# A three-block loop written out, with the next block's transposes between output matmuls and each block's router inside the next block's head loop

## The diff under test

The loop over the three blocks is written out in every engine's program, so waits are on constants, and code is left away where a block does not need it (the third block's work for a fourth; the copies that keep or drop a state after the first block). Two pieces of work are put elsewhere:

- The next block's 24 transposes go between the output matmuls: eight behind each tile of column group 1. The order on DVE and ACT follows: DVE interleaves the first norm with the additions of group 0, hT's low parts with those of group 1.
- A block's router goes into the head loop of the next block: half a tile's transposes (four) behind items 8, 10, 14, 16, 20 and 22 in bank 7, ACT's copy one item later, the tile's eight router matmuls behind items 12, 18 and 24, the bias one item later. h2T shrinks to one tile. ACT issues the stores of XR and H in steps 1, 2 and 3 of the next head loop. The loads of XR and H move from weight group W_Z to W_Z+2.
- The third block's router stands behind its output product, tile by tile, with a buffer h2E.

```diff
+        ROUTE_AT = (8, 10, 14, 16, 20, 22)
...
-            with sp.Fori(0, SUPER) as s:
-                for r in range(AHEAD, NP_SB + AHEAD):
-                    if r == PIECE0[W_Z]:
+            for s in range(SUPER):
+                for r in range(AHEAD, NP_SB + (AHEAD if s + 1 < SUPER else 0)):
+                    if r == PIECE0[W_Z + 2]:
...
+            def store2(j, s):
+                act.wait_ge(n2_h, tot(s, TPS, j + 1))
+                act.dma_start(x2_dram[bass.ds((s * TPS + j) * P, P)], XR[j][:]).then_inc(x2_st[j], 16)
+                act.dma_start(h2_dram[bass.ds((s * TPS + j) * P, P)], H[j][:]).then_inc(h2_st[j], 16)
...
+                    if s and i - 1 in ROUTE_AT:
+
+                        k = ROUTE_AT.index(i - 1)
+                        act.wait_ge(n2_tr, tot(s - 1, 2 * TPS, k + 1))
+                        act.wait_ge(log_mm, tot(s - 1, TPS, k // 2))
+                        act.activation(h2T[:, k % 2 * 512:(k % 2 + 1) * 512], ps[:, B_G, :], ACT.Copy).then_inc(n2_cp, 1)
+                    if s and i in (1, 2, 3):
+                        store2(i - 1, s - 1)
...
+                if s + 1 < SUPER:
+                    for j in range(TPS):
+                        hT_evac(j, s + 1)
+                    for _ in split_hi(0, s + 1):
+                        pass
+                    square2(0, s)
+                    square2(1, s)
+                    for _ in split_hi(1, s + 1):
+                        pass
+                    square2(2, s)
...
                 for j in range(TPS):
+                    add_x2(0, j, s)
+                    if more:
+                        norm1(j, s + 1)
+                for _ in split_lo(W_OUT + 2, s):
                     pass
                 for j in range(TPS):
+                    add_x2(1, j, s)
+                    if more:
+                        hT_lo_part(j, s + 1)
+                if more:
+                    for _ in split_lo(0, s + 1):
+                        pass
+                for j in range(TPS):
+                    add_x2(2, j, s)
+                    if not more:
+                        norm2(j, s)
+                if more:
+                    for _ in split_lo(1, s + 1):
+                        pass
+                    for j in range(TPS):
+                        norm2(j, s)
...
-                pe.wait_ge(log_add, s * TPS + SEED)
+                if s:
+                    pe.wait_ge(x2_add, SEED + s * 3 * TPS)
...
+                    if s and i in ROUTE_AT:
+                        k = ROUTE_AT.index(i)
+                        if k == 0:
+                            pe.wait_ge(dec_e, s * 3 + (SEED + 3))
+                        route_transposes(k, s - 1)
+                    if s and i - 2 in ROUTE_AT[1::2]:
+                        j = ROUTE_AT.index(i - 2) // 2
+                        route_logits(j, s - 1, h2T, B_G, 0)
...
                         out_chunks(j, DC - 1 if o < 2 else 0, DC).then_inc(out_mm, 1)
-
-                for j in range(TPS):
-                    pe.wait_ge(n1_h, s * TPS + (TPS + j + 1))
-                    transposes(j, H[j]).then_inc(n1_tr, 1)
...
+                        if n == 1 and s + 1 < SUPER:
+                            pe.wait_ge(n1_h, s * TPS + (TPS + j + 1))
+                            transposes(j, H[j]).then_inc(n1_tr, 1)
...
+            last_transposes(0)
+            pe.wait_ge(x2_add, SEED + SUPER * 3 * TPS)
+            route_logits(0, last, h2E[:, 0:D], 0, 0)
+            last_transposes(1)
+            route_logits(1, last, h2E[:, D:2 * D], 1, 0)
+            last_transposes(2)
+            pe.wait_ge(log_add, SEED + last * TPS + 1)
+            route_logits(2, last, h2E[:, 2 * D:3 * D], 0, 0)
```

More of the change, by code:

```diff
@@ L181, in build @@
         oT_end = place[0]
-        h2T = at("h2T", [P, TPS * D])
+        h2E = at("h2E", [P, TPS * D])
+        place[0] = oT_end
+        h2T = at("h2T", [P, D])
         place[0] = oT_end
@@ L450, in _ @@
             sp.wait_ge(fin_st, 16)
[L451 removed]
+            sp.wait_ge(raw_st, 16 * 2)
         @block.scalar
@@ L596, in _ @@
                 act.wait_ge(mT_lo, tot(s, DC, DC))
-                for j in range(TPS):
-                    rms_sum(j, s + 1, False)
+                if s + 1 < SUPER:
+                    for j in range(TPS):
+                        rms_sum(j, s + 1, False)
                 for _ in split_hi(W_OUT + 2, s):
                     pass
[L601 to L623, removed]
+                if s + 1 < SUPER:
+                    for j in range(TPS):
[7 more added lines that the diff above has]
+                    square2(2, s)
+            last = SUPER - 1
+            for j in range(TPS):
+                square2(j, last)
+            for j in range(TPS):
+                for g in range(2):
+                    act.wait_ge(n2_tr, tot(last, 2 * TPS, 2 * j + g + 1))
+                    act.activation(h2E[:, j * D + g * 512:j * D + (g + 1) * 512], ps[:, GB[j] + g, :], ACT.Copy)\
+                       .then_inc(n2_cp, 1)
+                store2(j, last)
         @block.gpsimd
@@ L648, in _ @@
             pool.wait_ge(g_scaled, 3)
-            with pool.Fori(0, SUPER) as s:
-                pool.sem_clear(pool_step)
-                step[0] = 0
+            for s in range(SUPER):
                 for i in range(ITEMS + 4):
@@ L742, in _, with norm2, add_x2, add_logits @@
             vec.wait_ge(g_scaled, 3)
-            with vec.Fori(0, SUPER) as s:
-                vec.sem_clear(vec_step)
-                step[0] = 0
+            step[0] = 2
+            def norm2(j, s):
+                vec.wait_ge(n2_rstd, tot(s, TPS, j + 1))
+                vec.wait_ge(n1_tr, SEED + min(s + 1, SUPER - 1) * TPS + j + 1)
+                vec.wait_ge(n2_tr, SEED + s * 2 * TPS)
+                vec.wait_ge(h2_st[j], s * 16 + 16)
+                vec.scalar_tensor_tensor(H[j][:], XR[j][:], rn[:, 3 + j:4 + j], gffn[:], ALU.mult, ALU.mult)\
+                   .then_inc(n2_h, 1)
+            def add_x2(n, j, s):
+                c0, cn = OUT_COLS[n]
+                vec.wait_ge(out_mm, s * 3 * TPS + (SEED + n * TPS + j + 1))
+                vec.wait_ge(xr_in[j], s * 16 + 16)
+                vec.tensor_tensor(XR[j][:, c0:c0 + cn], XR[j][:, c0:c0 + cn],
+                                  ps[:, (n * TPS + j) % 2, 0:cn], ALU.add).then_inc(x2_add, 1)
+            def add_logits(j, s, bank, c0):
+                vec.wait_ge(log_mm, tot(s, TPS, j + 1))
+                vec.tensor_tensor(logits[:, s * TPS + j, 0:36], ps[:, bank, c0:c0 + 36], rb[:], ALU.add)\
+                   .then_inc(log_add, 1)
+            for s in range(SUPER):
                 splits = split_lo(W_HEAD + 1, s)
@@ L970, in _ @@
                 pe.sem_inc(sm_, SEED)
-            for sm_ in (*x2_st, *h2_st, raw_st):
+            for sm_ in (*x2_st, *h2_st):
                 pe.sem_inc(sm_, 16)
@@ L1041, in _ @@
                             elif c == 0:
-                                st = RAW[:, h % HEADS, :] if j == 0 else SW[:, k % 4, 0, :]
+                                st = RAW[:, h % HEADS, :] if s == 0 and j == 0 else SW[:, k % 4, 0, :]
                             else:
```

122 lines of the change are left out of this document (56 added, 66 removed).

## The computation

```python
h = rmsnorm(x, g_mix)
rq, rk, rv, rg, gq, gk, gv, gg, glr, z_ret, z_gla = split(h @ w_in)
m = sigmoid(z_ret) * (retention(h) @ w_br_ret) + sigmoid(z_gla) * (gla(h) @ w_br_gla)
x = x + m @ w_out
h2 = rmsnorm(x, g_ffn)
lg, le = h2 @ w_router_group + b, h2 @ w_router_expert + b    # 4 groups, 32 experts
x = x + sum over 2 chosen experts of gate * ((silu(h2 @ w_gate[e]) * (h2 @ w_up[e])) @ w_down[e])
y = rmsnorm(x, g_final)
```

## The kernel as it stood

| | us |
|---|---|
| median of 3 runs | 1683.41 (1682.82 to 1687.01) |
| the profiled execution, first to last instruction (its span) | 1681.4 |
| outside the span, to the median | 2.0 |
| PE busy | 1519.8 (90%) |
| DVE busy | 1050.2 (62%) |
| ACT busy | 880.8 (52%) |
| mixer, three blocks | 0 to 972 |
| sorting | 972 to 1029 |
| experts and last norm | 1029 to 1681 |

### One profiled run, no edit

The page is one execution under the profiler, slowest core; times in us unless marked ns, Lnnn a source line. Parts: engine busy times, 40 slices in busy tenths (PEclk is TensorE's granted clock), DMA queues, the critical chain, the costliest instruction groups (busy, mean ns, idle before and its releaser), DMA issues. The chain is left out here.

```text
span 1681.4 us, 25555 instructions
## 1 busy us (share of the span) xinstructions
PE 1519.8 (90%) x8198; PEld 1272.6 (76%) x8198; DVE 1050.2 (62%) x1523; ACT 880.8 (52%) x1187; POOL 352.3 (21%) x492
## 2 busy tenths in 40 slices
PE   6999999999999998999999923999999999999980
PEld 5888899988889998888899912666766666666660
DVE  4665444536644443565444543888988888888863
ACT  4644433355444334644433313777777777777752
POOL 1212111002221110112121022223222222322223
PEclk9999999889999997999999856999999999999995
DMA  6224343322334333224333255999999999999966
GB/s 223 76 89 165 104 139 124 109 96 87 104 141 150 114 101 140 85 83 163 116 113 127 76 178 192 383 374 372 375 382 374 376 378 380 377 373 379 382 214 234
DMA packets 72849, 355.14 MB, mean 211 GB/s; under 512 B 10881, under 2 KB 11154, under 8 KB 48034
## 3 DMA queue, kind: packets, MB, share of 16 engines
q1 hardware_dynamic: 58562, 313.72, 50.6%
q0 software_dynamic: 9824, 25.28, 6.4%
q10 hardware_dynamic: 4368, 14.94, 2.3%
HBM read 326.09 MB, written 28.28 MB: 211 GB/s over the span
## 5 line engine op out<-in xcount | busy, mean ns | idle before, releaser
L1169 DVE TENSOR_TENSOR wlo<-est,whi 128x2048 fp32r<-128x2048 f32 x193 | 440.4, 2290 | 110.9 <-ACT whi L1165 84.1
L1165 ACT ACTIVATE whi<-est 128x2048 fp32r<-128x2048 f32 x193 | 368.4, 1916 | 146.4 <-DMA est<-wexp 104.5
L718 DVE TENSOR_TENSOR w<-stage,w 128x1024 fp32r<-128x1024 f32 x175 | 224.3, 1309 | 79.9 <-ACT w L482 78.1
L482 ACT ACTIVATE w<-stage 128x1024 fp32r<-128x1024 f32 x175 | 178.5, 1054 | 126.4 <-PE ps L959 116.4
L1524 PE MATMUL ps<-whi,xT 128*96 128x512 f32 x512 | 205.6, 401 | 21.7 <-DVE xT L1474 21.7
L1526 PE MATMUL ps<-whi,xT 128*96 128x512 f32 x512 | 203.5, 398 | 0.0
L1525 PE MATMUL ps<-wlo,xT 128*96 128x512 f32 x512 | 202.6, 396 | 0.0
L957 PE MATMUL ps<-w,hT 128*128 128x384 f32 x576 | 199.1, 346 | 0.0
L959 PE MATMUL ps<-w,hT 128*128 128x384 f32 x576 | 193.0, 335 | 0.0
L958 PE MATMUL ps<-w,hT 128*128 128x384 f32 x576 | 192.8, 335 | 0.0
L957 PE MATMUL ps<-hT,w 128*128 128x384 f32 x408 | 141.4, 347 | 8.5 <-issue 5.0
(11 more groups left out here) (214 smaller groups left out, 2754.1 us busy)
## 6 DMA issues: line engine op xcount, KB each, us to landing
est<-wexp SPq DMA_DIRECT2D x193, 1024.0 KB, 13.1
stage<-wmix SPq DMA_DIRECT2D x175, 512.0 KB, 4.2
H<-x_all SPq DMA_DIRECT2D x12, 512.0 KB, 8.2
XR<-x_all SPq DMA_DIRECT2D x9, 512.0 KB, 6.0
x_scratch<-XR ACTq DMA_DIRECT2D x9, 512.0 KB, 5.4
h_scratch<-H ACTq DMA_DIRECT2D x9, 512.0 KB, 6.2
cx<-x_scratch SPq DMA_DIRECT2D x9, 512.0 KB, 7.0
y_all<-co ACTq DMA_DIRECT2D x9, 512.0 KB, 6.2
```

The lines of the kernel that those rows point to most:

```text
L482: act.activation(whl[w % 2][0][:, q * PIECE:(q + 1) * PIECE], stage[r % STAGE][:], ACT.Copy)\
L718: vec.tensor_tensor(whl[w % 2][1][o], stage[r % STAGE][:], whl[w % 2][0][o].bitcast(F32), ALU.subtract).then_inc(w_lo, 1)
L1165: act.activation(whi[q][:], est[q][:], ACT.Copy).then_inc(e_hi[q], 1)
L1169: vec.tensor_tensor(wlo[q][:], est[q][:], whi[q][:].bitcast(F32), ALU.subtract).then_inc(e_lo[q], 1)
```

## Expected

PE was taken to bound the mixer, leaving 82.3 us at boundaries and tail; transposes 2 x 3.3, boundaries 2 x 5.1, router 2 x 8.2 and tail 20.3 make 53.5, so 1683.4 - 28.8 = 1654.6 us, range 1644 to 1668.

## Timing with the edit

Change in run time: -1.7%.

The changed kernel takes 1655.95 us (median; 1655.35 to 1657.79) beside 1683.56 us for the kernel before: a ratio of 0.9831, with an interval of 0.9817 to 0.9845. That is 27.6 us faster; the prediction said 28.8, and 1654.6 us. The profiled execution has a span of 1653.7 us, against 1681.4.

The account below looks back on a forecast made before the run.

Parts of the forecast that it names:

- What bounds the kernel: Mixer: PE is full inside blocks, so only 82.3 us between output products and what follows them can be reached.
- the signs named as showing the forecast wrong: PE waiting for ACT in a head loop's first four items, a clock dip in a head loop, expert stage length changed.
- Transposes, 3.3 us each time: Between output matmuls: 24 transposes cost 2.78 us at full clock plus some 0.5 for ways in and out; bounds 2.8 and 5.9.
- Boundary, 5.1 us: Between blocks: one wait and glr at full clock remain, so head 0 starts 5.1 us after the last output matmul.
- The cover: At a boundary: glr hides head 0's weight splitting, done 4.65 us after the output product, inside 5.1 us.
- the rival's 15: At two boundaries: late head 0 weights or hT idle PE 5 us and lower the clock, losing 15 us: 1670 us; chance 0.10.
- Router, 8.2 us a block: In the next head loop: 2.8 us transposes, 5.1 matmuls (bounds 5.1 and 10.35), 0.3 edges.
- Stores and loads, 0: ACT's stores in head-loop steps 1 to 3 and moved XR and H loads cost 0; stores up to 4 us a block.
- Written-out code, 0; the loop's end inside the 30.43: Whole mixer: straight code costs no gap; the loop end's part of a 2.42 us gap is already in the 30.43 us boundary.
- Tail, 20.3 us: Behind the third block: a chain of norm, transposes, copies and router at low clock ends at 20.3 us, against 21.35 before.
- The slower rival, short groups that drop the clock: Head loops: PE idles at eighteen inserts, each paid with 2.7 us, 48 us against 28.8 gained: 1703 us; chance 0.04.
- the better case: Tail keeps full clock (6 us), short groups cost no edges and gain from constant waits (3 us): about 1646 us; chance 0.08.

Follow-up runs that it names:

- The repeat: The changed kernel itself, unaltered, measured once more beside other runs: 1654.29 us, ratio 0.9816 to the kernel before.
- the run with the transposes back: Changed kernel with the next block's 24 transposes, their copies and low parts again behind the last output matmul: 1664.19 us, ratio 0.9878.
- The run with late weights: Changed kernel with DVE's second norm of all three tiles ahead of the low part of head 0's weights at both boundaries: 1669.80 us.
- The router doubled and apart: Changed kernel with head-loop router instructions issued twice, the two copies of 16 logit matmuls parted by a head's 24 wide ones: 1670.45 us.
- the run with the loop alone: Kernel before with its loop over the three blocks written out and nothing moved: 1680.41 us, ratio 0.9966.
- The runs on the tail: Changed kernel, last block reordered: PE transposes two tiles before first logits, DVE adds tiles 1 and 2 before tile 1's norm; both 1647.38, PE 1651.68, DVE 1654.93 us.
- the run with the router back: Changed kernel with every block's router behind its own output product, in the order of the kernel before: 1673.82 us, ratio 0.9927.

## Review

### Why the prediction was right, step by step

**What bounds the kernel.** It was right that the boundaries and the tail are all that can be reached. One reading of the earlier trace rows was not: PE's line dips at the second boundary alone, and it is the clock's line that shows both. The sum of the terms was 53.5 us, and the first trace has 5.4 + 10.1 + 15.6 + 19.9 = 50.9, against 82.3 before, a gain of 31.4. To that comes a head 0 that starts 0.7 us earlier in block 0 (27.98 against 28.70), and from it goes 1.4 us in block 0, below: 30.7 us at the mixer's end. The 3.0 us of scatter behind it make this the 27.7 of the span. So the hit within 1.4 us is partly luck: the terms were 2.6 us too high, and the scatter took as much back. The repeat gained 29.5 us. Two of the signs named as showing the forecast wrong did appear, and neither can be put on the change: the stretch behind the mixer was not as long as before (the scatter), and the clock dips in a head loop, in block 0, behind matmuls that all versions have.

**Transposes, 3.3 us each time.** Measured 2.68. The half microsecond for the ways in and out was not there; the 2.78 of the earlier trace rows was the whole price. That moving them pays at all was put down to the wait and the low clock behind them, and the run with the transposes back shows both (2.66 us idle, glr at 5.78).

**Boundary, 5.1 us.** Measured 5.03 and 5.04. The cover was sized at half a microsecond (4.65 against 5.1) and is 0.18: DVE's low part starts 0.2 us later than by the rows that it was taken from. The run with late weights shows that anything beyond goes to the end, 15.5 us for 5.0 us of delay at each of two places, as the rival's 15 said.

**Router, 8.2 us a block.** Measured 7.79. Taking half of the low clock's row was the right choice between the bounds, 3.47 to 1.87 for 16 records; the reason, that the transposes halve exactly, was a little off, since their groups start 1.74 us apart at the low clock (328.08 to 329.82) and 0.93 at the full one. The router doubled and apart bears the price out within its noise, 16.2 us for two blocks.

**Stores and loads, 0.** Right: the stores by the copies' idle times above, the moved loads since PE has no idle time over 0.15 us in the output products of blocks 1 and 2.

**Written-out code, 0; the loop's end inside the 30.43.** Right: it is 2.0 us of the first boundary, and 5.0 us in all by the run with the loop alone. Block 0 takes 291.12 us instead of 287.03; 2.68 of that are transposes, and the rest is a head at a lower clock, which is told below.

**Tail, 20.3 us.** (Its terms add to 20.2.) Measured 19.9, and its first router matmuls at 4.6 us behind the output product where 5.0 were worked out. The chain was read rightly, but as something given. The runs on the tail show that the changed kernel's order, on PE most of all, costs some 6 us there, and that the old order on PE was the better one for it. With that old order, and without the third block's work for a fourth, the run with the router back has a tail of 14.6 us where the kernel before has 21.35; the new order gave most of that back. What the prediction put into the better case, a tail at full clock, is not how the gain came: with 14.0 us the tail's last 32 matmuls still take 6.88 us, as in the earlier trace rows.

**The slower rival, short groups that drop the clock.** It did not decide, but its effect is there, by another way. In the seven traces with single router rows, and the one with rows apart, 5 of 54 rows of 16 are followed by a head of 24 matmuls that takes some 5.9 us instead of 4.4, 1.5 us each; the rival had all eighteen inserts at 2.7. PE does not stand still ahead of them, which the rival assumed. One of the five, in the run with late weights (the row, the head's first matmul and the one behind the head, 5.93 us later):

```profile
416.13 1.87 PE L1029 MATMUL ps<-wr,h2T 128*128 128x36 f32 x16
417.84 0.62 PE L993 MATMUL ps<-w,hT 128*128 128x384 f32 x1
...
423.77 0.65 PE L1069 MATMUL ps<-pS,kd 128*64 128x128 f32 x4
```

The page of the Trainium skill that was named beside it ("TensorE: Matmul & The Clock Gate", section "A second HAM failure mode: psum-queue depth-cycling") tells of swings that come from short idle times; here no idle time stands ahead of the row of 32 at 411.04 nor behind it, and the clock falls all the same.

### What to carry to other kernels

Work that must be done by the bounding engine was best put where that engine is busy with wide matmuls: 24 transposes and 48 narrow matmuls cost about 8 us there, and 18 to 20 us as a chain between two blocks (22.9 and 24.55 less the 5.0 that stay), where each link waits for other engines and the clock falls in the gaps. Such work should stand in short rows between wide ones, since a doubled row can cost more than twice. When a chain over several engines stays at the end, try its order on each engine by itself: each engine works its own program in order, and in the order chosen here the tail was some 6 us longer than with another.

### What the hardware showed that was not expected

The clock can fall while PE is busy, behind a row of matmuls with few columns, and whether it does differs from one row to the next of the same kernel. The decay's 24 matmuls of 2 columns (L1133), which all versions have in each block, are followed by a head at a lower clock in 10 of 36 places over the twelve traces. One of them, in the second trace of the changed kernel, and the stretch behind it:

```profile
367.68 1.56 PE L1133 MATMUL ps<-cst,la 128*64 128x2 f32 x24
```

```profile
369.17:375.08 5.91, 5.91 (x26) 0.71 0.30 89
```

Against 4.37 us at full clock that is 1.5 us. The first trace of the changed kernel has one such head, in block 0, the second has two, and the kernel before happened to show none in its trace. So part of what parts the two traces of the changed kernel is one step of about 1.5 us in the mixer. Away from the boundaries, every slow head in the head loops of the twelve traces stands behind a row of such narrow matmuls, of the decay or of the router. The length of the row is not all: the decay's rows last 1.5 us, no longer than the router's of 16, and are followed by a slow head more often (10 of 36 against 5 of 54). Why one row sets it off and the next does not is open.
